# Retention heads: output formed token by value dimension, norm by row, turned back on TensorE

**Profiler page.** One profiled execution on the slowest core, in us unless ns is written; L12 is line 12 of the kernel. 1 busy time (PEld: TensorE's weight loads), 2 busy tenths in 40 slices (PEclk: granted clock), 3 DMA queues, 4 the chain that ended last, 5 costly groups with the idle time before them and its releaser, 6 DMA issues.

```text
span 2248.2 us, 45052 instructions
## 1 busy us (share of the span) xinstructions
PE 2211.3 (98%) x17914; PEld 2179.9 (97%) x17914; DVE 1548.8 (69%) x2066; ACT 1025.2 (46%) x1310; POOL 1053.1 (47%) x800
## 2 busy tenths in 40 slices
PE   8999999999999999899999999999999999999997
PEld 7999999999999999899999999999999999999997
DVE  5789466666666634877777777777766766766687
ACT  5452233332323323566666666666434433343454
POOL 3534333333335654454445544554545444554553
PEclk9999999999999999999999999999999999999998
DMA  7525144434433446276677666777866666665632
GB/s 234 148 76 160 53 100 99 98 98 98 98 95 94 149 132 179 85 203 191 189 201 209 193 191 193 203 205 246 264 227 218 220 193 210 228 200 184 200 106 86
DMA packets 460429, 368.62 MB, mean 164 GB/s; under 512 B 20370, under 2 KB 422994, under 8 KB 459986
## 3 DMA queue, kind: packets, MB, share of 16 engines
q1 hardware_dynamic: 448850, 346.85, 52.4%
q10 hardware_dynamic: 11408, 19.38, 2.9%
HBM read 287.80 MB, written 77.80 MB: 163 GB/s over the span
## 4 chain that ended last, share of the span: by engine, by line
PE 85%; DVE 6%; issue 3%; DMA 3%; ACT 2%; POOL 1%; SPq 0%; ACTq 0%; DVEq 0%; POOLq 0%
PE psum L795 58%; PE psum L758 25%; DMA w_raw<-in_w_in_dram 2%; PE psum L792 1%; DVE score L1907 1%; POOL w_lo L686 1%; ACT w_hi L1304 0%; DVE psum L2188 0%; SPq L495 0%; DVE rk L1782 0%; DMA x_transposed<-xr 0%; ACT a_hi L1307 0%; ACT relu_p L1307 0%; ACT w_hi L1556 0%; DVE ndiag L2441 0%
## 5 line engine op out<-in xcount | busy, mean ns | idle before, releaser
L719 POOL TENSOR_TENSOR w_lo<-raw,w_hi 128x512 fp32r<-128x512 f32 x512 | 671.0, 1337 | 648.7 <-ACT w_hi L1556 642.9
L795 PE MATMUL psum<-bs,w_hi 128*128 128x260 f32 x3584 | 646.2, 283 | 2.1 <-DVE xr L2313 1.4
L686 POOL TENSOR_TENSOR w_lo<-w_raw,w_hi 128x512 fp32r<-128x512 f32 (+1 forms) x268 | 358.0, 1358 | 517.6 <-ACT w_hi L1304 513.5
L758 PE MATMUL psum<-a_hi,w_hi 128*128 128x260 f32 (+2 forms) x2016 | 587.7, 292 | 3.4 <-DVE a_lo L1814 3.0
L758 PE MATMUL psum<-a_hi,w_lo 128*128 128x260 f32 (+2 forms) x2016 | 578.0, 287 | 0.0
L758 PE MATMUL psum<-a_lo,w_hi 128*128 128x260 f32 (+2 forms) x2016 | 576.6, 286 | 0.0
L795 PEld LDWEIGHTS psum<-bs,w_hi 128*128 128x128 f32 x3584 | 552.2, 188 | 3.3 <-issue 3.0
L795 PE MATMUL psum<-bs,w_lo 128*128 128x260 f32 x1792 | 506.1, 282 | 0.0
L758 PEld LDWEIGHTS psum<-a_hi,w_hi 128*128 128x128 f32 (+1 forms) x2016 | 379.5, 188 | 9.8 <-issue 4.6
L758 PEld LDWEIGHTS psum<-a_lo,w_hi 128*128 128x128 f32 (+1 forms) x2016 | 379.2, 188 | 2.7 <-issue 1.9
L758 PEld LDWEIGHTS psum<-a_hi,w_lo 128*128 128x128 f32 (+1 forms) x2016 | 379.1, 188 | 0.0
(11 more groups left out here) (338 smaller groups left out, 3569.7 us busy)
## 6 DMA issues: line engine op xcount, KB each, us to landing
raw<-in_w_up_dram SPq DMA_DIRECT2D x128, 512.0 KB, 6.8
raw<-in_w_down_dram SPq DMA_DIRECT2D x128, 512.0 KB, 4.7
bs<-hidden_blocks SPq DMA_DIRECT2D x56, 1040.0 KB, 8.2
w_raw<-in_w_in_dram SPq DMA_DIRECT2D x100, 512.0 KB, 3.7
hidden_blocks<-hc_hi SPq DMA_DIRECT2D x32, 910.0 KB, 4.5
hidden_blocks<-hc_lo SPq DMA_DIRECT2D x32, 910.0 KB, 8.5
w_raw<-in_w_out_dram SPq DMA_DIRECT2D x32, 512.0 KB, 4.1
x_transposed<-xr ACTq DMA_DIRECT2D x2, 2080.0 KB, 7.4
```

The lines of the kernel that those rows point to most:

```text
L686: last = nc.gpsimd.tensor_tensor(w_lo[:, slot, part, 0:cols], w_raw[:, raw, part, 0:cols], w_hi[:, slot, part, 0:cols].bitcast(F32), ALU.s ...
L719: last = nc.gpsimd.tensor_tensor(w_lo[:, ring(n), part, :], raw[:, b, part, :], w_hi[:, ring(n), part, :].bitcast(F32), ALU.subtract)
L758: last_mm = nc.tensor.matmul(out[:, half, :], w[:, slot, k, 0:cols], a[:, k0 + k, tokens], start=(first and k == 0 and part == 0), stop=(l ...
L795: return nc.tensor.matmul(out, lhsT, rhs, start=start, stop=stop, skip_group_check=True)
```

**Old kernel.**

| what | value |
|---|---|
| time, median of 3 runs | 2248.46 us (2247.6 to 2249.26) |
| the profiled execution's own time | 2250.04 us, span 2248.2 us |
| PE (TensorE matmul) busy | 2211.3 us, 98% |
| DVE (VectorE) busy | 1548.8 us, 69% |
| ACT (ScalarE) busy | 1025.2 us, 46% |
| POOL (GpSimd) busy | 1053.1 us, 47% |
| chain that ended last | PE 85%, DVE 6%, issue 3%, DMA 3%, ACT 2%, POOL 1% |
| granted TensorE clock | 0.994 |

**Task.**

```python
def ret_chunk(R, q, k, v, lg):
    ...
    inner = jnp.einsum('bhij,bjhe->bihe', jnp.einsum('bihd,bjhd->bhij', q, k) * decay[None], v)
    cross = jnp.einsum('bihd,bhde->bihe', q, R) * jnp.exp((i + 1.0)[:, None] * lg[None, :])[None, :, :, None]
    ...
    return R_new, inner + cross

def finish(x, attn_o, ret_o, gr, w_out, norm2_g, w_up, w_down, final_norm_g):
    rn = ret_o * lax.rsqrt(jnp.mean(jnp.square(ret_o), -1, keepdims=True) + EPS)
    rg = rn.reshape(b, n, RET_HEADS * RET_DV) * jax.nn.silu(gr.astype(jnp.float32))
    mixed = jnp.concatenate([attn_o.astype(x.dtype), rg.astype(x.dtype)], -1) @ w_out
    x = x + mixed
    u = rmsnorm(x, norm2_g) @ w_up
    x = x + jnp.square(jax.nn.relu(u)) @ w_down
    return rmsnorm(x, final_norm_g)
```

**Modification.** The prompt's output is formed token by value (128 tokens on the partitions, four blocks of 128 values), the samples' as 8x128: the operands of the products of fills 17 and 18 are exchanged. ScalarE squares it, VectorE sums by row into five columns of `st`, Sqrt and `newton` run on 128x5, and VectorE multiplies the output in PSUM by row into `ro` and `rk`. TensorE turns these back (four transposes of 128x128 and one of 8x128) into the banks of fills 19 and 20, at k-step 9 of the next head's first tile, or after the last head at k-step 6 of the second unit of the output projection. VectorE multiplies the turned output from PSUM with the gate into `mix`. The products with the matrix of ones and the copies of the output are gone.

```diff
@@ -39,7 +39,7 @@
 
 TILE_QI, TILE_QA, TILE_VA, TILE_HEAD, TILE_OUT, TILE_MLP = 2, 10, 18, 19, 51, 67
 TAKEN0 = 2
-FILLS_A, FILLS, TAKES = 13, 21, 22
+FILLS_A, FILLS, TAKES = 13, 21, 21
 GROUP, QUARTERS = 32, 4
 LOWS_V, LOWS_G = (8, 9, 15), (0, 1, 2, 3, 4, 5, 6, 7, 10, 11, 12, 13, 14)
 PV_FROM = 10
@@ -441,7 +441,7 @@
                 "head_q", "halves_swapped", "ret_q", "ret_k", "head_bank_full", "head_bank_taken", "head_max",
                 "head_exp", "head_p", "decay_loaded", "state_loaded", "prompt_state_stored",
                 "sample_state_stored", "sample_spread", "ret_squared", "gate_tanh",
-                "ret_sqrt", "head_done"))
+                "ret_norm", "head_done"))
         (s_t1h, s_t1p, s_t1, s_xb, s_n2, s_n2m, s_n2v, s_n2s, s_nf, s_nfm, s_nfv, s_nfs, s_yt,
          s_yx, s_ye, s_out, s_rn, s_chain) = (
             sem(n) for n in (
@@ -775,10 +775,10 @@
             def x_split(k):
                 pe.wait_ge(s_a0, k + 1)
 
-            def mixed_and_squares(k):
-
-                if k == 2:
-                    squares(NH - 1)
+            def mixed_and_output(k):
+
+                if k == 6:
+                    turn_output(NH - 1)
                 mixed_split(k)
 
             def mixed_split(k):
@@ -1051,12 +1051,12 @@
                         last = turn(B[:, x, k * P:(k + 1) * P], rk[:, k * P:(k + 1) * P], P)
                     last.then_inc(s_xp, 1)
 
-                def squares_before(k):
-
-                    if k == 2:
-                        squares(i - 1)
-
-                head_tile(0, ready=sample_outputs if first else squares_before)
+                def output_turned_in_tile(k):
+
+                    if k == 9:
+                        turn_output(i - 1)
+
+                head_tile(0, ready=sample_outputs if first else output_turned_in_tile)
                 if first:
                     sample_own_outputs()
                 head_tile(1, between=values_and_scores)
@@ -1074,19 +1074,20 @@
                     mm(B[:, fill(13 + k), 0:P], ktok[:, k, :], vtok_r[:, k, :]).then_inc(s_xp, 1)
                 x = fill(17)
                 for k in range(QB):
-                    mm(B[:, x, k * P:(k + 1) * P], vtok_r[:, k, :], sd_h[:, k * P:(k + 1) * P], start=(k == 0), stop=False)
+                    mm(B[:, x, k * P:(k + 1) * P], sd_h[:, k * P:(k + 1) * P], vtok_r[:, k, :], start=(k == 0), stop=False)
                 for k in range(1, QB):
                     pe.wait_ge(s_xd, e0 + taken(12 + k))
-                    last = mm(B[:, x, k * P:(k + 1) * P], rc[:, k - 1, :], qd[:, k - 1, :], start=False)
+                    last = mm(B[:, x, k * P:(k + 1) * P], qd[:, k - 1, :], rc[:, k - 1, :], start=False)
                 last.then_inc(s_xp, 1)
-                mm(B[:, fill(18), 0:NS], o_part[:, :], owner[:, :]).then_inc(s_xp, 1)
-
-            def squares(i):
-
-                for n, cols in enumerate((slice(0, NP_), slice(NP_, T))):
-                    pe.wait_ge(s_sq, 2 * i + 1 + n)
-                    pe.wait_ge(s_xd, TAKES * i + bank_free(19 + n))
-                    mm(B[:, head_bank(19 + n), 0:cols.stop - cols.start], ones[:, :], rv[:, cols]).then_inc(s_xp, 1)
+                mm(B[0:NS, fill(18), 0:P], owner[:, :], o_part[:, :]).then_inc(s_xp, 1)
+
+            def turn_output(i):
+
+                pe.wait_ge(s_xd, TAKES * i + taken(18))
+                for k in range(QB):
+                    last = turn(B[:, head_bank(19), k * P:(k + 1) * P], ro[:, k * P:(k + 1) * P], P)
+                last.then_inc(s_xp, 1)
+                turn(B[:, head_bank(20), 0:NS], rk[0:NS, P:2 * P], NS).then_inc(s_xp, 1)
 
             head(0, first=True)
             with pe.Fori(1, NH) as i:
@@ -1097,7 +1098,7 @@
                     pe.wait_ge(s_evac, TILE_OUT + t - 1)
                 n += unit_of(TILE_OUT)
                 unit(n, n % RING, a_hi, a_lo, pair((TILE_OUT + t) % 2), half == 0, half == 1, 8 * half,
-                     ready=mixed_and_squares if (t, half) == (0, 0) else mixed_split).then_inc(s_used, 1)
+                     ready=mixed_and_output if (t, half) == (1, 0) else mixed_split).then_inc(s_used, 1)
             for t in range(2, KT - 2):
                 m = TILE_OUT + t
                 tile(m, m, unit_of(m), unit_of(m))
@@ -1485,15 +1486,15 @@
                 act.wait_ge(s_xp, FILLS * i + 18)
                 act_fn(rv[:, 0:NP_], B[:, 0, :], ACT.Square).then_inc(s_sq, 1)
                 act.wait_ge(s_xp, FILLS * i + 19)
-                act_fn(rv[:, NP_:T], B[:, 1, 0:NS], ACT.Square).then_inc(s_sq, 1)
+                act_fn(rk[0:NS, 0:P], B[0:NS, 1, 0:P], ACT.Square).then_inc(s_sq, 1)
 
                 act.wait_ge(s_xd, TAKES * i + taken(16))
                 act.dma_start(rs_p[0, one(i), :, :].rearrange("a d e -> (a d) e"), rst[:, :]).then_inc(s_rst, 16)
                 act.dma_start(rs_s[:, one(i), :, :].rearrange("b a (h l) e -> (b a) h (l e)", l=NS), rs[:, :, :]).then_inc(s_rso, 16)
                 if last:
                     mixed(11, 12)
-                act.wait_ge(s_xd, TAKES * i + taken(20))
-                act_fn(rk[:, :], rv[:, :], ACT.Sqrt).then_inc(s_hs, 1)
+                act.wait_ge(s_hs, 2 * i + 1)
+                act_fn(st[:, 50:55], st[:, 55:60], ACT.Sqrt).then_inc(s_hs, 1)
 
             with act.Fori(0, NH - 1) as i:
                 act_head(i)
@@ -2133,25 +2134,29 @@
                                            ).then_inc(s_xd, 1)
                 scaled(halves(rg[:, :]), m0 + 3, (TILE_HEAD + 1) % 2)
                 dve.wait_ge(s_sq, 2 * i + 1)
-                v.tensor_copy(ro[:, 0:NP_], B[:, full(17), :]).then_inc(s_xd, 1)
+                v.tensor_reduce(st[:, 45:49], rv[:, 0:NP_].rearrange("p (k n) -> p k n", n=P), X, ALU.add)
                 dve.wait_ge(s_sq, 2 * i + 2)
-                v.tensor_copy(ro[:, NP_:T], B[:, full(18), 0:NS]).then_inc(s_xd, 1)
+                step(v.tensor_reduce(st[0:NS, 49:50], rk[0:NS, 0:P], X, ALU.add))
+                v.tensor_scalar(st[:, 55:60], st[:, 45:50], 1.0 / P, EPS, ALU.mult, ALU.add).then_inc(s_hs, 1)
                 if final:
                     mixed_low(8)
                     mixed_low(9)
-                for n, cols in enumerate((slice(0, NP_), slice(NP_, T))):
-                    v.tensor_scalar(rv[:, cols], B[:, full(19 + n), 0:cols.stop - cols.start], 1.0 / P, EPS,
-                                    ALU.mult, ALU.add).then_inc(s_xd, 1)
-
                 dve.wait_ge(s_th, i + 1)
                 step(v.scalar_tensor_tensor(out=rg[:, :], in0=t2[:, :], scalar=1.0, in1=rg[:, :],
                                             op0=ALU.add, op1=ALU.mult))
-                dve.wait_ge(s_hs, i + 1)
-                newton(rk[:, :], rv[:, :], rq[:, :])
-                step(v.tensor_tensor(rk[:, :], rk[:, :], ro[:, :], ALU.mult))
-                v.scalar_tensor_tensor(out=row(mix, i + NH), in0=rk[:, :], scalar=0.5, in1=rg[:, :],
-                                       op0=ALU.mult, op1=ALU.mult).then_inc(s_head, 1)
-
+                dve.wait_ge(s_hs, 2 * i + 2)
+                newton(st[:, 50:55], st[:, 55:60], st[:, 60:65])
+                v.tensor_tensor(ro[:, 0:NP_].rearrange("p (k n) -> p k n", n=P),
+                                B[:, head_bank(17), :].rearrange("p (k n) -> p k n", n=P),
+                                st[:, 50:54].unsqueeze(2).to_broadcast([P, QB, P]), ALU.mult).then_inc(s_xd, 1)
+                v.tensor_scalar(rk[0:NS, P:2 * P], B[0:NS, head_bank(18), 0:P], st[0:NS, 54:55], None, ALU.mult
+                                ).then_inc(s_xd, 1)
+                v.scalar_tensor_tensor(out=row(mix, i + NH)[:, 0:NP_], in0=B[:, full(19), :], scalar=0.5, in1=rg[:, 0:NP_],
+                                       op0=ALU.mult, op1=ALU.mult).then_inc(s_xd, 1)
+                v.scalar_tensor_tensor(out=row(mix, i + NH)[:, NP_:T], in0=B[:, full(20), 0:NS], scalar=0.5,
+                                       in1=rg[:, NP_:T], op0=ALU.mult, op1=ALU.mult).then_inc(s_head, 1)
+
+            v.memset(st[:, 49:50], 1.0)
             with step.loop(NH - 1, 15) as i:
                 dve_head(i)
             dve_head(NH - 1, final=True)
```

**Forecast.** TensorE was taken to bound the kernel; 3.2 us saved in eight heads plus 1.4 us of waits made 4.6 us, less a little: 2244.0 us predicted, between 2242.3 and 2247.0 (faster 0.48, within 0.2% 0.45, slower 0.07).

**Outcome.** New time over old: 1.0022, so close to no change.

| | before | after |
|---|---|---|
| time, median of 12 runs | 2248.93 us (2247.6 to 2252.26) | 2254.55 us (2251.61 to 2256.83) |
| profiled execution, span | 2250.04 us, 2248.2 us | 2254.39 us, 2252.6 us |
| PE busy, DVE busy | 2211.3 us, 1548.8 us | 2210.8 us, 1490.8 us |

The ratio is 1.0022, 95% interval 1.0015 to 1.0029: slower by about 5 us, although VectorE has 58 us less to do.

A forecast was written before the change was run, and what follows sets the result against it.

The forecast's parts named there:

- the 4.6 that were forecast: Whole kernel: 3.2 us saved in eight heads plus 1.4 us of waits after the last head, less a little.
- TensorE bounds, and VectorE's saving is off the path.: First head to output projection: TensorE 98% busy, so VectorE's saving, above all the 3.40 us reciprocal, is worth nothing by itself.
- The waits after the last head go: After the last head: TensorE's waits of 0.97 us for the squares and 0.43 us for the last low part go.
- less a little for a possible short wait at the last turn: Last turn: a possible short wait, as VectorE's two low parts still stand ahead of the norm; no figure given.
- The price of the norm there: Norm after the last head: no sum of its own; in each head about 4.2 us to the scaled output.
- The order on VectorE: Last turn: VectorE's two low parts still stand ahead of the norm, priced only as "a little".
- The clock was not in the sum: TensorE's clock: the prediction has no term for it.
- 0.4 us saved in each head: Each head: ones product's 1.00 us goes; five transposes cost about 0.52, the larger sample product about 0.07.
- No new wait in the heads: Turn in each head: scaled output near 502.4, TensorE at k-step 9 at 503.6, slack 1.2 us.
- The slower case that the prediction named: Heads: chain slowed by GpSimd and others runs 2.4 us longer, seven heads wait 1.2 us each: 2252 us; slower 0.07.

**Why the prediction was wrong.**

The main cause of the slower time is the turn after the last head, where TensorE transposes the normed output back. TensorE stood idle there for 4.7 us and came back at half its clock, which cost another 1.9 us. With that turn moved from the second unit of the output projection to k-step 13 of the third, and nothing else changed, the kernel took 2249.17 us instead of 2254.55, 0.9989 of the time of the kernel before instead of 1.0022 (each beside its own runs of that kernel). So the change without this wait saves about 2.5 us of the 4.6 that were forecast: the profiles have 1.1 us of it in the heads and 1.3 behind them.

The chain that TensorE waits for after the last head, VectorE's timeline in the kernel before:

```profile
730.49 0.69 DVE L2136 COPY ro<-psum 128x512 f32<-128x512 f32 x1 [2.77 <-ACT rv L1307]
...
739.41 1.15 DVE L1785 TENSOR_TENSOR rq<-rv,rk 128x520 f32<-128x520 f32 x1
740.60 1.68 DVE L1786 TENSOR_TENSOR rq<-rq,rk 128x520 f32<-128x520 f32 x1
742.31 1.41 DVE L1787 TENSOR_SCALAR rq<-rq 128x520 f32<-128x520 f32 x1
743.75 0.70 DVE L1788 TENSOR_TENSOR rk<-rk,rq 128x520 f32<-128x520 f32 x1
...
746.62 0.70 DVE L2056 TENSOR_TENSOR a_lo<-mix,a_hi 128x520 fp32r<-128x520 f32 x1 [0.69 <-ACT a_hi L1444]
```

- **TensorE bounds, and VectorE's saving is off the path.** Right. VectorE lost 58 us of work, TensorE's busy time changed by 0.5 us, and the time went with TensorE's idle time.
- **The waits after the last head go (0.97 us for the squares, 0.43 for the last low part), "less a little for a possible short wait at the last turn".** This step failed, and decided the sign. The old waits went, but the new one took 4.7 us. The change brings the answer forward: counted from the output projection's first product, TensorE waited in the kernel before for the last row's low part, ready after 19.5 us (727.86 to 747.32), and now waits for the scaled output, ready after 15.0 (727.08 to 742.04). But the change also makes TensorE ask sooner. Before, it first needed this norm at k = 15 of the third unit, 19.1 us after that product (727.86 to 746.94, where its wait begins); after, it needs it for the turn, 10.2 us after it (727.08 to 737.24, one distance of 0.12 behind the last product's start). The request moved ahead by nine microseconds, the answer by four and a half.
- **The price of the norm there.** The prediction gave the norm after the last head no sum of its own. In the heads, which it did price, the pass for the gate on 128x520 takes 0.70 us and a product on 128x5 takes 0.17. After the last head GpSimd subtracts without a break, and VectorE's steps took 1.80 us for the gate's pass, 3.61 for the low parts of two rows of `mix`, which stand ahead of this norm, and 0.93 to 1.20 for each short product. Each of the four products on 128x5 ended within 0.03 us of the end of a GpSimd instruction. With five of GpSimd's subtractions cut to 8 columns the gate's pass took 0.69 us and the low parts 1.30, and TensorE did not wait (2247.23 us). The Trainium skill, "SBUF — State Buffer", section "Who interferes with whom", calls the pair of ports that VectorE and GpSimd share an exclusive lock, and says that a VectorE instruction with two SBUF inputs contends with a GpSimd instruction that reads SBUF; the trace agrees, with 0.17 us turned into about 1.2 us beside GpSimd's instructions of 1.26 us. The TENSOR_SCALAR on 128x5, which has one input, was held up too (1.19 us). Such a short instruction pays here for the hold-up as a long one does, so cutting 128x520 to 128x5 saved almost nothing on these four steps: the four passes on 128x520 took 4.9 us there before, the four on 128x5 take 4.5.
- **The order on VectorE.** The prediction named the two low parts that stand ahead of the last norm and gave them no price but "a little". They took 3.61 us. With them behind the norm the wait at the turn was 0.17 us and the time 2249.39 us, although the short products were still held up. The chain from VectorE's first pass behind the squares to the scaled output took 12.6 us; with the low parts behind it 8.1 us (732.75 to 740.82), with GpSimd's subtractions cut 7.5 us (728.65 to 736.17), and TensorE asks 7.8 us after that pass began (729.44 to 737.24 in the changed kernel). So either of the two, taken away alone, was enough. Of the 5.1 us that the chain lost with GpSimd's subtractions cut, 3.4 are in the low parts and the gate's pass and 1.65 in the four short products, two of which were still held up.
- **The clock was not in the sum.** It was put at nothing, without a reason. With forty transposes in TensorE's idle time ahead of the turn the kernel took 2252.17 us, the granted clock stayed at 1.00, and the stage from the last head's sample product to the MLP was 1.9 us shorter than with idle time. The Trainium skill, "TensorE: Matmul & The Clock Gate", section "What's actually happening", has TensorE at 1.2 GHz when idle; the trace agrees with a granted clock of 0.50 from 742 to 746 us, and products 0.22 us apart.
- **0.4 us saved in each head.** The direction was right, the size was not: seven head periods shortened by 1.12 us, 0.16 each. The product with the matrix of ones gave its 1.00 us back. But the turn costs 0.68 us, not 0.52, which had been scaled down from ten transposes (half of their 1.01 us is 0.51); and the exchanged sample product makes the run from the cross-chunk products to the next projection 1.08 us instead of 0.82, 0.26 more and not 0.07. These terms leave 0.06 us; the other 0.1 us of each head are not accounted for one by one.
- **No new wait in the heads.** Right. The scaled output was forecast for 502.4 and TensorE for 503.6; they came at 501.9 and 503.4, and none of the seven turns in the heads waited. The slower case that the prediction named, a chain held up by GpSimd, did happen, but once, after the last head, and not in the seven heads where it was placed.

In the profiled execution there is 1.2 us more at the down projection, a wait for the load of `hidden_blocks`. It was 0.5 us with GpSimd's subtractions cut, 0.2 with the wait filled, and nothing with the turn moved or with the norm put first; whether it belongs to the change stays open.

**What to carry to other kernels.**

When a chain is shortened, look also at where its consumer now asks for it: here the answer came four and a half microseconds sooner and the request nine. Price the last round of a loop by its own rows: other engines are at other work there, and here four short VectorE steps beside a busy GpSimd cost 0.93 to 1.20 us each, about as much as one of GpSimd's instructions, instead of 0.17. A wait of TensorE can cost clock as well, here 1.9 us behind 4.7, so move the request, or put the chain's work ahead of other work, before making the chain itself shorter.

**What the runs showed of the hardware.**

Short dependent VectorE steps did not slip through between GpSimd's instructions: each of four products on 128x5 waited for one, 4.5 us in all instead of 0.7. A reciprocal on 128x5 just ahead of them took its usual 0.19 us.

Transposes kept TensorE's clock up: it stayed at 1.00 through forty of them, which ran 0.11 us apart, and fell to 0.50 when the same place was idle. At the start of the kernel, where TensorE does nothing else, transposes of 128x128 run 0.21 us apart at first and 0.11 later.

Kernels that are equal up to the first head reached its sample product between 323.9 and 328.4 us. A difference of a few microseconds between two single executions is therefore read better from the stage where the change acts: its six readings here, 184.9 to 191.8 us, put the kernels nearly in the order of their ratios.
